# A first projection whose opening body crosses its two output groups in two other PSUM banks, with the norm's square sums later, the norm's gains loaded first and matmuls on zeros ahead

**Profiler page.** How to read it: one execution, slowest core, us unless ns; L and a number is a source line. 1 busy time by engine, 2 the same in 40 slices (tenths; PEclk the granted TensorE clock), 3 DMA queues, 4 the chain that set the end, 5 groups by cost and what they waited for, 6 DMA issues and landing times.

```text
span 2734.9 us, 57760 instructions
## 1 busy us (share of the span) xinstructions
PE 2649.5 (97%) x22814; PEld 2634.5 (96%) x22814; DVE 1812.8 (66%) x2326; ACT 1305.1 (48%) x1514; POOL 313.8 (11%) x325
## 2 busy tenths in 40 slices
PE   7999999997999999999989988999999999999998
PEld 7999999997999999999989988999999999999998
DVE  5555555747888888864466888867577677765444
ACT  4334455344555555444455344554455555554443
POOL 1000000032000000011100867700100000000000
PEclk9999999998999999999999999999999999999999
DMA  6666555563565566566655444455656666666664
GB/s 223 192 192 181 154 162 179 169 214 109 192 195 199 190 198 194 181 208 196 180 170 182 148 146 139 138 180 185 207 184 187 198 192 192 187 200 196 194 193 139
DMA packets 137657, 496.65 MB, mean 182 GB/s; under 512 B 15280, under 2 KB 15280, under 8 KB 137392
## 3 DMA queue, kind: packets, MB, share of 16 engines
q1 hardware_dynamic: 136800, 492.24, 58.2%
q10 hardware_dynamic: 720, 2.49, 0.2%
HBM read 492.57 MB, written 2.10 MB: 181 GB/s over the span
## 4 chain that ended last, share of the span: by engine, by line
PE 85%; DVE 9%; DVEq 3%; ACT 2%; issue 1%; DMA 1%; SPq 0%; ACTq 0%
PE bank L396 83%; DVE w_lo L855 3%; ACT w_hi L607 1%; DVE act_lo L886 1%; PE ps_n L396 1%; DVEq L1167 1%; PE ps_o L396 0%; DVEq L1126 0%; DVE hT L909 0%; DVE proj L1218 0%; PE ps_a L396 0%; DVEq L1137 0%; DVEq L1158 0%; DVE pr L1168 0%; DVEq L1170 0%
## 5 line engine op out<-in xcount | busy, mean ns | idle before, releaser
L855 DVE TENSOR_TENSOR w_lo<-w_raw,w_hi 128x1024 fp32r<-128x1024 f32 x928 | 1130.8, 1231 | 758.9 <-ACT w_hi L607 757.1
L607 ACT ACTIVATE w_hi<-w_raw 128x1024 fp32r<-128x1024 f32 x928 | 976.0, 1055 | 1098.9 <-PE bank L396 985.3
L396 PE MATMUL bank<-act_hi,w_hi 128*128 128x256 f32 x5600 | 1334.7, 280 | 40.4 <-DVE act_lo L886 33.7
L396 PE MATMUL bank<-act_lo,w_hi 128*128 128x256 f32 x5600 | 1322.7, 278 | 0.0
L396 PEld LDWEIGHTS bank<-act_hi,w_hi 128*128 128x128 f32 x5600 | 1060.8, 189 | 42.8 <-DVE act_lo L886 23.7
L396 PEld LDWEIGHTS bank<-act_lo,w_hi 128*128 128x128 f32 x5600 | 1060.8, 189 | 0.8
L396 PE MATMUL bank<-act_hi,w_lo 128*128 128x256 f32 x5600 | 754.5, 277 | 7.5 <-DVE w_lo L855 7.5
L396 PEld LDWEIGHTS bank<-act_hi,w_lo 128*128 128x128 f32 x5600 | 692.5, 189 | 8.1 <-DVE w_lo L855 8.1
L396 PE MATMUL bank<-f_hi,w_hi 128*128 128x256 f32 x1408 | 327.9, 276 | 0.0
L396 PE MATMUL bank<-f_lo,w_hi 128*128 128x256 f32 x1408 | 327.8, 276 | 0.0
L396 PEld LDWEIGHTS bank<-f_hi,w_hi 128*128 128x128 f32 x1408 | 264.4, 188 | 0.0
(11 more groups left out here) (204 smaller groups left out, 1662.9 us busy)
## 6 DMA issues: line engine op xcount, KB each, us to landing
w_raw<-in_w_up SPq DMA_DIRECT2D x352, 512.0 KB, 4.2
w_raw<-in_w_in SPq DMA_DIRECT2D x252, 512.0 KB, 4.1
w_raw<-in_w_down SPq DMA_DIRECT2D x176, 512.0 KB, 4.2
w_raw<-in_w_out SPq DMA_DIRECT2D x64, 512.0 KB, 4.7
w_raw<-in_w_ple_gate SPq DMA_DIRECT2D x32, 512.0 KB, 4.8
w_raw<-in_w_branch_attn SPq DMA_DIRECT2D x16, 512.0 KB, 3.6
w_raw<-in_w_branch_a SPq DMA_DIRECT2D x8, 512.0 KB, 4.1
w_raw<-in_w_branch_b SPq DMA_DIRECT2D x8, 512.0 KB, 3.5
```

What stands on the lines that cost most here:

```text
L396: return pe.matmul(o, l, r, start=start, stop=stop, skip_group_check=True)
L607: act.activation(w_hi[:, k, 0:n, :], w_raw[:, k, 0:n, :], ACT.Copy).then_inc(hi_ready, 1)
L855: dve.tensor_tensor(w_lo[:, k, 0:n, :], w_raw[:, k, 0:n, :], w_hi[:, k, 0:n, :].bitcast(F32), ALU.subtract).then_inc(lo_ready, 1)
```

**Starting point.**

- time, median of 3 runs (lowest to highest): 2735.43 us (2735.33 to 2736.7)
- the profiled execution: its own time, its span: 2736.64 us, 2734.9 us
- PE busy over the span: 2649.5 us (97%)
- DVE, ACT, POOL busy: 1812.8 us (66%), 1305.1 us (48%), 313.8 us (11%)
- share of DMA, queue of the weights: 58.2% of 16 engines' span
- rounding one piece to `w_hi` on ACT, mean: 1055 ns
- remainder of one piece, `w_lo`, on DVE, mean: 1231 ns
- PE busy from 0 to 10, 10 to 20, 20 to 30, 30 to 40 us: 0.00, 4.75, 7.26, 10.00 us
- matmul records from 40 to 50 us: 91

**Task.**

```python
def rmsnorm(x, g):
    xf = x.astype(jnp.float32)
    y = xf * lax.rsqrt(jnp.mean(xf * xf, axis=-1, keepdims=True) + RMS_EPS)
    return (y * g.astype(jnp.float32)).astype(x.dtype)

def first_block(x, p, g_mix_pre, w_in, ...):
    h = x
    u = rmsnorm(h, g_mix_pre[i])
    proj = u @ w_in[i]
    ...          # two attentions, gates, w_out, feed-forward, per-layer embedding
```

**Modification.** In the first projection alone, the first body visits pieces as (group 0, piece 0), (group 1, piece 0), (group 0, piece 1), ... so that each quarter of the activations serves two pieces in a row. Its groups go to `ps_a[0]` and `ps_a[1]` and the second body, now written out too, to the usual banks. For group 0 of the first body PE's order within a piece becomes `w_hi` by `act_hi`, `w_lo` by `act_hi`, `w_hi` by `act_lo`, with a wait for each. The squares move from pieces 0 to 3 to pieces 4 to 7, the matmuls with ones from piece 3 to piece 7, the root from piece 7 to piece 11, and the evacuations after it to pieces 11, 12 and 15. The 16 columns of `g_mix_pre` are a transfer of their own at the head of ACT's queue; the other parameters come behind the four quarters of x, and the tables behind piece 5 of the weights. PE starts with 12 float32 matmuls on a zeroed `rstd`.

```diff
+ACROSS = tuple((s, j) for j in range(4) for s in range(2))
...
+        st_in.crossed, st_in.spare, st_in.written_out, st_in.hi_first = ACROSS, ps_a, 2, 0
+        st_in.late = {11: [(0, 0)], 12: [(0, 1)], 15: [(1, 0)]}
...
-                        if st is st_in and first and at == 1:
+                        if st is st_in and first and at == 5:
                             sp.dma_start(tab[:, :], a["tables"]).then_inc(tab_landed, 16)
...
+                        if first and s == 0 and st.hi_first is not None:
+                            pe.wait_ge(hi_ready, q + 1)
+                            for t in range(n):
+                                if t % 2 == 0:
+                                    pe.wait_ge(x_hi_ready, st.hi_first + 2 * j + t // 2 + 1)
+                                for c in range(2):
+                                    mm(ps[:, c * TOK:(c + 1) * TOK], w_hi[:, k, t, c * P:(c + 1) * P],
+                                       xh[:, x0 + j * PIECE_KT + t, :], j == 0 and t == 0 and c == 0, False)
+                            pe.wait_ge(lo_ready, q + 1)
+                            for t in range(n):
+                                for c in range(2):
+                                    mm(ps[:, c * TOK:(c + 1) * TOK], w_lo[:, k, t, c * P:(c + 1) * P],
+                                       xh[:, x0 + j * PIECE_KT + t, :], False, False)
+                            pe.wait_ge(*st.x_ready(j))
+                            for t in range(n):
+                                for c in range(2):
+                                    last = mm(ps[:, c * TOK:(c + 1) * TOK], w_hi[:, k, t, c * P:(c + 1) * P],
+                                              xl[:, x0 + j * PIECE_KT + t, :], False, j == st.pieces[s] - 1 and t == n - 1)
+                            last.then_inc(piece_used, 1)
...
-                return lambda piece: sum_squares(n) if piece == (5 if n else 3) else None
+                return lambda piece: sum_squares(n) if piece == {0: 7, 2: 5, 5: 5}[n] else None
...
+            pe.wait_ge(zeros, 1)
+            for _ in range(12):
+                mm(ps_n[:, 0:TOK], rstd[:, 0:P], rstd[:, :], True, True)
             stream(st_in, sums_beside(0))
...
                 for t in range(4 * c, 4 * c + 4):
+                    if n == 2 and t == 4 * c + 2:
+                        act.wait_ge(resid_ready, 2 * c + 2)
                     last = act.activation(act_hi[:, t, :], hT[:, t, :], ACT.Copy, scale=param(gain, t))
-                last.then_inc(x_hi_ready, 1)
+                    if t % 2:
+                        last.then_inc(x_hi_ready, 1)
...
-                        if n in (0, 2):
-                            for j in (2 * piece, 2 * piece + 1):
-                                square(n, j, j % 2, hT[:, 2 * j:2 * j + 2, :])
-                    if piece == 7:
+                    if n == 2 and piece < 4 or n == 0 and 4 <= piece < 8:
+                        for j in (2 * (piece % 4), 2 * (piece % 4) + 1):
+                            square(n, j, j % 2, hT[:, 2 * j:2 * j + 2, :])
+                    if piece == (7 if n else 11):
                         root(n)
...
+            act.dma_start(par[:, 0:DT], a["params"][:, 0:DT]).then_inc(first_landed, 16)
             for c in range(4):
                 act.dma_start(hT[:, 4 * c:4 * c + 4, :], a["xT"][:, 4 * c:4 * c + 4, :]).then_inc(x_landed[c], 16)
                 if c == 0:
-                    act.dma_start(par[:, :], a["params"]).then_inc(par_landed, 16)
-            act.wait_ge(par_landed, 16)
+                    act.preload_act_table(ACT.Sqrt)
+            act.dma_start(par[:, DT:], a["params"][:, DT:]).then_inc(par_landed, 16)
             act.wait_ge(consts, 1)
             stream(st_in, None, norm_beside(0))
+            act.wait_ge(par_landed, 16)
...
+            dve.memset(rstd[:, :], 0.0).then_inc(zeros, 1)
             dve.memset(small_c[:, 0:1], EPS)
             dve.memset(small_c[:, 1:2], 1.0).then_inc(consts, 1)
+            round_off(0, 0)
+            def beside_in(piece):
+                if 1 <= piece < 4:
+                    round_off(0, piece)
+                if piece == 11:
+                    root(0)
+
+            last = stream(st_in, scaled_to(st_in, proj1), beside_in)
             dve.wait_ge(par_landed, 16)
...
-            round_off(0, 0)
-            last = stream(st_in, scaled_to(st_in, proj1), round_off_beside(0))
```

More of the change, by code:

```diff
@@ L97, in __init__ @@
         self.x, self.x_ready, self.evac = x, x_ready, evac
-        self.crossed = False
+        self.crossed, self.spare, self.late, self.hi_first = (), None, {}, None
+        self.written_out = 1
         self.pieces = [-(-kt // PIECE_KT) for _, _, kt, _ in slots]
@@ L103, in walk @@
     def walk(self, first):
-        if first and self.crossed:
-            return list(CROSSED)
-        return [(s, j) for s, n in enumerate(self.pieces) for j in range(n)]
+        crossed = self.crossed if first else ()
+        return list(crossed) + [(s, j) for s, n in enumerate(self.pieces) for j in range(n) if (s, j) not in crossed]
     def through(self, i, s):
-        if self.crossed and isinstance(i, int) and i == 0:
-            return max(n for n, (at, _) in enumerate(CROSSED) if at == s) + 1
+        if isinstance(i, int) and i == 0:
+            return max(n for n, (at, _) in enumerate(self.walk(True)) if at == s) + 1
         return i * self.ppb + sum(self.pieces[:s + 1])
@@ L119, in place @@
     done = {"act": 0, "dve": 0}
-    owner = []
+    owner, before, last = [], [], {}
     for st in stages:
@@ L123, in place @@
         n = st.bodies * len(st.slots)
-        for _ in range(n):
+        for g in range(n):
             done[st.evac] += 1
             owner.append((st.evac, done[st.evac]))
+            at = ("spare", id(st.spare), g) if st.spare and g < 2 else ("bank", (group + g) % 2)
+            before.append(last.get(at))
+            last[at] = group + g
         piece += st.bodies * st.ppb
@@ L129, in place @@
     for st in stages:
-        st.owner = owner
+        st.owner, st.before = owner, before
     return piece, group
@@ L235, in build @@
         par_landed, tab_landed, p_landed = sem("par_landed"), sem("tab_landed"), sem("p_landed")
+        first_landed, zeros = sem("first_landed"), sem("zeros")
         raw_landed = [sem(f"raw_landed{i}") for i in range(RING)]
@@ L317, in build, with bank_of, with_epilogue @@
         for st in (st_up, st_gate, st_up2):
-            st.crossed = True
+            st.crossed = CROSSED
+        st_in.crossed, st_in.spare, st_in.written_out, st_in.hi_first = ACROSS, ps_a, 2, 0
+        st_in.late = {11: [(0, 0)], 12: [(0, 1)], 15: [(1, 0)]}
         place(stages)
         def bodies(eng, st, body):
-            body(0, True)
-            if st.bodies > 1:
-                with eng.Fori(1, st.bodies) as i:
+            for i in range(st.written_out):
+                body(i, i == 0)
+            if st.bodies > st.written_out:
+                with eng.Fori(st.written_out, st.bodies) as i:
                     body(i, False)
-        def with_epilogue(eng, st, piece, epilogue, beside=None, carried=None, carry_at=3):
+        def bank_of(st, i, s):
+            if st.spare and isinstance(i, int) and i == 0 and s < 2:
+                return st.spare[s]
+            return bank[(st.group0 + s) % 2]
+        def with_epilogue(eng, st, piece, epilogue, beside=None, carried=None, carry_at=None, ahead=0):
             n = len(st.slots)
@@ L336, in body @@
                 for at, (s, j) in enumerate(st.walk(first)):
[L337 to L340, removed]
+                    if not (first and at < ahead):
+                        piece(i, at, s)
+                    if isinstance(i, int) and beside:
+                        beside(i * st.ppb + at)
+                    if first and carried and at == (min(3, st.pieces[0] - 1) if carry_at is None else carry_at):
                         carried()
-                    if j == min(3, st.pieces[s] - 1) and epilogue and not (first and s == 0):
+                    if isinstance(i, int) and st.late:
+                        for e in st.late.get(i * st.ppb + at, ()) if epilogue else ():
+                            epilogue(*e)
+                    elif j == min(3, st.pieces[s] - 1) and epilogue and not (first and s == 0):
                         epilogue(i if s else i - 1, (s - 1) % n)
@@ L365, in body @@
                 def body(i, first, st=st):
-                    at_row = [col(i) if first else sp.snap(col(i)) for _, col, _, _ in st.slots]
+                    at_row = [col(i) if isinstance(i, int) else sp.snap(col(i)) for _, col, _, _ in st.slots]
                     for at, (s, j) in enumerate(st.walk(first)):
@@ L403, in body @@
                         _, _, kt, x0 = st.slots[s]
[L404 to L410, removed]
+                        ps = bank_of(st, i, s)
+                        if j == 0 and isinstance(i, int):
```

(67 more changed lines are left out.)

**Outcome.** About level: a run takes 0.23% less time than it did.

The changed kernel takes 2730.69 us (median of 20 runs, 2728.15 to 2732.76); the kernel before takes 2736.93 us in as many runs beside it (2734.5 to 2740.85). The ratio is 0.9977 with a 95% interval of [0.9971, 0.9983]: 6.2 us faster, where 8.8 us were forecast. The profiled execution took 2730.59 us.

The account below looks back on a forecast made before the run. PE was taken to bound the kernel, short of work only at the start. Lost there: 21.8 us before (15.25 + 1.9 + 2.74 + 1.9), 13.0 after (12.0 - 0.9 + 1.9); saving 8.8 gives 2726.5 us, range 2723.3 to 2729.5.

Parts of the forecast that it names:

- The step that failed: Whole kernel: PE bounds it and lacks work only at the start, so the 8.8 us saved there should reach the end.
- The level: Whole program: a saving of 8.8 us was to give 2726.5 us, range 2723.3 to 2729.5.
- First start: Opening: first weights at 6.33 us, `w_hi` 1.06, first quarter of `act_hi` 1.69, so 9.1; PE resumes at 12.0.
- The gap and the clock: Opening, after eight `w_hi` by `act_hi` matmuls: PE waits about 2.8 us for `w_lo`; the clock falls again, losing 1.9 us.
- The second wait: First body, behind its first piece: the 2.74 us wait goes, as each quarter of x serves two pieces, 5.4 us of PE.
- The other side: Pieces 5 to 16 or a bank: later squares, root and evacuations make PE wait 10 us, near 2737 us; slower 0.02.

**Why the prediction missed, and what of it held.**

**The main cause of the measured outcome.** PE starts its real work 6.3 us sooner, at 8.94 us instead of 15.25: the first rounding no longer waits for all parameters (9.44 us before), the first eight matmuls no longer wait for the remainder `act_lo`, and the square sums on POOL no longer run beside it. Behind that start PE waits once, 2.1 us instead of 2.7, and runs one stretch at the lower clock where it ran two. So the second body of the first projection starts at 37.34 us instead of 45.80. Of these 8.5 us, 6.1 reach the end in the traces and 6.2 in the medians. Runs show the part of the squares: put back beside the first four pieces, they cost 3.1 us of the 8.5. What the loads and the new order of the products carry of the rest was read from the traces; no run undid either alone.

**The step that failed: PE "is short of work only at the start, so a microsecond taken from the start should reach the end".** The opening's saving was forecast as 8.8 us and measured as 8.5. It is still whole (8.7 us) when the second block's first projection with its attention and state scan begins. That stage then takes 321.9 us instead of 319.3, and behind it both kernels take the same (941.8 and 941.9 us). Second traces of both gave 322.3 and 319.3. Averaged over the program PE looked busy at 97%, but in this stage it is idle for some 28 us of 319, waiting on short chains of ACT, DVE and POOL; there, when the other engines come is part of the time. PE's row of the page before, in slices of 68.4 us, had shown that work runs short elsewhere too, with a 7 in the tenth slice and an 8 in the 21st, 24th and 25th, the last two inside this stage:

```profile
PE   7999999997999999999989988999999999999998
```

The changed code as such is not to blame: the same code with 29 more matmuls on zeros reached the stage when the old kernel does, took 318.8 us in it, and 2737.13 us in all, as slow as the old one (ratio 1.0001, interval 0.9992 to 1.0010). Nor does the moment decide it alone: a variant that reached the stage within 0.2 us of the changed kernel took 319.6 us there. Ten traces of eight kernels (both, and six variants) fall into two groups, four of 318.8 to 319.6 us and six of 321.0 to 322.4, and they part at the same place. In the four, PE runs six matmuls there at the lower clock, in 1.5 to 1.7 us; in the six they take 0.94 us, POOL's next step comes sooner beside DVE's work, and DVE is later for it. A faster PE there goes with the longer stage; that it makes it longer is argued, as no run moved the low clock alone. What puts the lower clock there in one kernel and not in another stays open.

**The level.** The forecast counted from 2735.43 us, a median of three runs; twenty gave 2736.93. The sum itself, 2735.43 less 8.8, is 2726.6 us and not 2726.5. Of the 4.1 us from there to the measured 2730.69, this is 1.5 us, the opening's 8.5 instead of 8.8 is 0.3, and the rest, 2.3, is the giving back. With the level of the twenty runs the upper end of the range would have been 2731.0 us, just above the measured time, so how far off the number was is in part chance of three runs; the giving back is not.

**First start.** Forecast: weights at 6.33, rounding and `act_hi` done at 9.1, PE resuming at 12.0. Measured: 9.60 and 12.49. The sum is near, its make-up was not: the weights were rounded from 4.89 on, and the first quarter of x, landing at 7.87, set the start. In the old kernel this quarter was the first transfer of its queue and landed at 6.5 us, hidden behind the parameters; in the changed one the gains go ahead of it.

**The gap and the clock.** Forecast: a wait of about 2.8 us for the weights' remainder, behind which the clock falls and eats what the zeros were to bring. Measured: a wait of 2.1 us, then 3.7 us at a mean granted clock of 0.55. This held. Without the zeros the ratio is 0.9976 instead of 0.9977. With the weights' remainder made before the first quarter of `act_lo`, the wait is gone, the granted clock stays at 1.00 and the second body starts 2.5 us sooner. That kernel takes 2728.08 us, but not for this reason: all but 0.2 of the 2.5 us by which it led were lost at the start of the first block's feed-forward, and its second block's attention stage happened to be of the shorter kind.

**The second wait.** It went, as forecast, but not for the reason given, that crossing lets each quarter of x serve two pieces. With the crossing undone alone the kernel takes 2730.92 us (ratio 0.9973) and the second body starts at 36.94 us, no later than with it. The squares' place matters: with them beside pieces 0 to 3 again it takes 2734.15 us crossed and 2733.49 uncrossed. Then the first quarter of `act_lo` takes 3.05 us instead of 1.68, PE waits 3.5 us instead of 2.1, and the lower clock lasts about 6 us instead of 3.7. The forecast used the 1.66 us of `act_lo` with POOL at rest, which was right, and left the squares out of the account of who makes the gain.

The Trainium skill, page "SBUF — State Buffer", section "Summary: rules for kernel authors", says that when a VectorE instruction has two SBUF inputs and the GpSimd operation reads SBUF, the second one to issue is blocked until the first finishes. The traces agree in direction: four such instructions take 1.67 to 1.68 us with POOL at rest, and 3.05 and 5.79 us beside its adds of 1.27 to 1.65 us each. Which of two waits, the traces do not tell by the starts: at the opening of the first block's feed-forward POOL's add starts 0.18 us ahead of the remainder of a weight piece on DVE in two kernels, and they took 2.54 and 1.21 us in one, 1.38 and 2.28 us in the other.

**The other side.** The later squares, root and evacuations were named as the strongest way to a slower kernel. They held up nothing: PE has no wait between 12.49 and 85 us, well past the last of them.

**What to carry to other kernels.**

Time saved ahead of a stage that PE does not bound need not arrive behind it: compare when each later stage is reached and left, not the spans alone, and do so for every variant, since two spans can differ by the right amount for another reason. At a start, order each engine's first operations by what the next engine needs first; here, one swap on DVE closed a 2.1 us wait and kept the clock up, which matmuls on zeros ahead of that wait could not. Before crediting a reordering, undo it alone: here the part that looked like the core of the change carried nothing, and a move of side work off a neighbouring engine carried 3 us.

**What the runs showed of the hardware that was not expected.**

The granted clock fell behind a wait of 2.1 us, though PE had run at the upper level just before it; behind waits of 1.19 and 0.56 us, in the variant with the weights' remainder first, it stayed at 1.00, and so it did in the changed kernel behind one of 2.55 us in the second block's attention. The first 512 KB of x needed 6.70 us from issue to use beside four weight pieces in flight, while the first weight piece, of the same size, was being rounded from 4.89 us on. And the second block's attention stage repeats its length to 0.4 us in two traces of one kernel, yet differs by up to 3.6 us (318.8 to 322.4) between kernels that run the same instructions in it, and the four short ones of ten traces are those in which six matmuls at one place ran at the lower clock.
